# A decoder layer that streams its weights: raw slots lent by x's region, lower bounds beside slab 0, products of zeros first, x's high parts ahead of slabs 1 to 3

## The chip, the cores and the metric

The kernel runs on the 8 cores of one Trainium2 chip. Each core computes its own rows: 32 positions of the prompt and up to two decode sequences of 4 tokens, 40 rows in all. The cores don't talk to each other, and each reads all weights. The metric is the device time of the slowest core, in microseconds (us).

## What is computed

One layer of a hybrid decoder (model width 2048, 256 prompt positions, 8 decode sequences of 4 tokens, everything in float32):

```python
u = rms_norm(x, norm_g) @ w_in                      # 5632 columns: q f i g (1024 each), q k v (1024, 256, 256)
ka = (1 - lb) * sigmoid(-f);  log_f = log(max(lb, 1e-20) + (1 - lb) * sigmoid(f))
oa, state = hgrn2_scan(silu(q), log_f, ka, i)       # 8 heads, state 128 x 128
ob = softmax(q k' / 8 + bias, with sinks) v         # 16 heads, 4 key heads, window 128
x = x + concat([rms_norm(oa) * silu(g), ob]) @ w_out
h = rms_norm(x, norm_ffn)
x = x + (silu(h @ w_gate) * (h @ w_up)) @ w_down    # inner width 5632
```

`lb`, the lower bounds, come from a softmax over the depth, which is 1.

## The kernel before

Products are made of high and low parts: each float32 operand is split into a high part in the fast 32-bit type and a rest in the same type. Weights arrive as 192 **slabs** of 128 x 2048 floats, 1 MB each, in the order of use. For each slab i

- SP issues the load (`load`, L358) into one of RAW = 5 slots of `raw`, after the low part of slab i - 5 is done (`low_done`);
- ACT copies it into `wh` (`high`, L503), one of 3 slots, once PE has used the slab 3 before (`used`);
- DVE subtracts into `wl` (`low`, L789), also one of 3;
- PE multiplies x's parts by the high part, then by the low part, and counts `used`.

Slab 0 comes in four pieces (L362, L496). Every engine runs one loop over the slabs; what else it has to do for the layer hangs in its function `at(i)` or `before(i)`, ahead of slab i's own work. So the place of an operation is written out by hand as a slab number, and each engine runs its list in order.

The slabs: 0 to 43 are w_in, by groups of 4 (f0, f1, then kv mixed with qb0, i0 with qb1, i1 with qa0 and qa1, then g0, g1); f, kv and i are multiplied with two tiles of 128 rows (own rows, and the positions before them), 24 products a slab; the others with the 104-row tile `own_s` of own high and low rows, 8 products. Slabs 44 to 59 are w_out (S_O = 44), 60 to 147 gate and up (S_FFN = 60), 148 to 191 w_down.

Names: `x_high` (L508) and `x_low` (L801) split x after its gain (L794), four quarters of two tiles, beside slabs 0 to 3. `reg_x` holds x's parts until slab 33 (the last of i1, `end("i1")` = 34), later `inner` at its front and `mix` behind it; POOL zeroes their unused rows at slab 37 (L459). The lower bounds: POOL fetches them (L414), DVE subtracts at slab 5 (L874), ACT takes Exp at slab 6 (L535), five DVE operations at slab 7 (L877 to L881), then POOL writes them out (L435) and reads them back broadcast over the partitions, twice 512 KB (L438), into `one_lb` and `floor_lb`. DVE's decay arithmetic at slabs 11 and 12 (L899 to L902) reads them. Sigmoids of f (L525, L526) are made by ACT at slabs 9 and 10, scaled by the root mean squares, which need the squares of x (L543) at slabs 7 and 8 and a product of PE ahead of slab 7 (L1200). Between slabs 34 and 47 ten rounds of decay sums (PE L1239, L1309, L1321; ACT L663, L669; DVE L987, L1000, L1009) run between the slabs. `k_til` and `k_hat` (L924, L927) are made at slab 44; `first_state` (PE, slab 47) and the head outputs (PE, slab 49) follow. In the feed-forward part ACT and DVE do a sum, a sigmoid and products for each block of 4 slabs.

Of the kernel before, what the change touches and what calls it, by code (L numbers as in the profile page):

```python
# [26 lines left out]
F32 = mybir.dt.float32  # L27
F32R = mybir.dt.float32r
ALU = mybir.AluOpType
# [4 lines left out]
P = 128  # L34
# [6 lines left out]
LOW = 64  # L41
# [72 lines left out]
UNITS = 2 * len(LEVELS)  # L114
DECAY = ((0, 5), (3, 6))
TILES = {"f0": (0, 1), "f1": (2, 3), "kv": (0, 5), "i0": (4, 2), "i1": (0, 5)}
# [86 lines left out]
def layer_kernel(nc, x_a, x_b, n_a, n_b, cache_k, cache_v, state_in, gains_d, heads_d, lower_d, sinks_d, table_d, weights,  # L203
# [5 lines left out]
    with ExitStack() as ctx:  # L209
# [3 lines left out]
        raw = sb("raw", [P, RAW, SLAB])  # L213
        wh = sb("wh", [P, WH, SLAB], F32R)
        wl = sb("wl", [P, WL, SLAB], F32R)
        reg_x = sb("reg_x", [P, 4 * D], F32R)
# [43 lines left out]
        mix = reg_x[:, NF * STAT:(NF + KD) * STAT].rearrange("p (k t) -> p k t", k=KD)  # L260
# [3 lines left out]
        def quarters(first, second):  # L264
# [57 lines left out]
            pool_outs seq_dve seq_act seq_pool""".split()  # L322
        s = {n: ctx.enter_context(nc.semaphore(n)) for n in names}
        raw_in = [ctx.enter_context(nc.semaphore(f"raw_in{i}")) for i in range(RAW)]
# [24 lines left out]
        def _(sp):  # L349
# [4 lines left out]
            def load(i):  # L354

                if i >= RAW:
                    sp.wait_ge(low_done, i - RAW + 1)
                sp.dma_start(raw[:, i % RAW, :], weights[i]).then_inc(raw_in[i % RAW], 16)  # L358
# [50 lines left out]
        def _(pool):  # L409
# [3 lines left out]
            pool.wait_ge(x_in[1], 16)  # L413
# [3 lines left out]
            pool.dma_start(sink[:, 0:1], sinks_d).then_inc(s["sink_in"], 16)  # L417
            pool.dma_start(first, c_first).then_inc(s["first_c"], 16)
# [9 lines left out]
            pool.wait_ge(s["xl_done"], 8)  # L428
            nc.gpsimd.memset(own_s[:, :, OWN:LOW].bitcast(F32), 0.0).then_inc(s["own_rest"], 1)
# [3 lines left out]

            pool.wait_ge(s["lb_small"], 1)
            pool.dma_start(bass.AP(lb_rows.tensor, 0, [[P, 8], [1024, 2], [1, P]]), lbs[:, 0:2, :]).then_inc(s["lb_out"], 16)  # L435
            pool.wait_ge(s["lb_out"], 16)
            for n, to in enumerate((one_lb, floor_lb)):
                pool.dma_start(to, bass.AP(lb_rows.tensor, 1024 * n, [[0, P], [1, 1024]])).then_inc(s["lb_in"], 16)  # L438
# [10 lines left out]
            def at(i):  # L449
# [7 lines left out]
                if i == 37:  # L457
                    pool.wait_ge(s["used"], end("i1"))
                    nc.gpsimd.memset(reg_x[:, 0:(NF + KD) * STAT].rearrange("p (k t) -> p k t", k=NF + KD)[:, :, OWN:LOW].bitcast(F32), 0.0)\  # L459
                        .then_inc(s["x_zero"], 1)  # L460
# [10 lines left out]
                if i == 46:  # L471
                    pool.wait_ge(s["lv_turned"], UNITS)
                    pool.wait_ge(s["diag_done"], 2)
                    pool.wait_ge(s["k_hat_done"], 1)
                    pool.dma_start(x2[0:OWN, :], n_a[0:OWN, :]).then_inc(s["own_in"], 16)
                n, j = divmod(i - S_FFN - 18, 8)
# [13 lines left out]
        def _(act):  # L490
# [7 lines left out]
            def high(i):  # L498

                act.wait_ge(raw_in[i % RAW], 16 * (i // RAW + (i % RAW > 0)))  # L500
                if i >= WH:
                    act.wait_ge(s["used"], i - WH + 1)
                nc.scalar.activation(wh[:, i % WH, :], raw[:, i % RAW, :], ACT.Copy).then_inc(high_done, 1)  # L503
# [25 lines left out]
            def at(i):  # L529
                if i == 5:  # L530
                    act.wait_ge(s["xh_done"], 8)
                    nc.scalar.activation(own_s[:, :, 0:OWN], xh[0][:, :, 0:OWN].bitcast(F32), ACT.Copy).then_inc(s["own_high"], 1)
                if i == 6:
                    act.wait_ge(s["lb_sub"], 1)
                    nc.scalar.activation(lbs[:, 0, :], lbs[:, 0, :], ACT.Exp).then_inc(s["lb_exp"], 1)  # L535
# [21 lines left out]
                if i == 17:  # L557
                    act.wait_ge(s["used"], end("kv"))
                    nc.scalar.activation(kv_a[:, :], bank[0][:, :], ACT.Copy, scale=rs[:, 0:1]).then_inc(s["kv_done"], 1)
# [183 lines left out]
                if 0 <= c < NC and j == 0:  # L743
                    act.wait_ge(s["inner_t"], c + 1)
                    act.wait_ge(s["x_zero"], 1)
# [15 lines left out]

            for i in range(N_SLABS):
                if i:
                    at(i)
                    high(i)
# [829 lines left out]
```

## Time and profile before

| | us |
|---|---|
| median of 3 runs | 711.66 (706.98 to 725.0) |
| the profiled execution, as a run | 710.32 |
| its span, slowest core (7) | 708.5 |
| spans of the cores | 701.0 to 708.5 |
| busy on core 7: PE, DVE, ACT, POOL | 560.1, 561.1, 468.1, 19.4 |
| HBM read | 210.97 MB |

The span runs from a core's first to its last instruction. Busy time of an engine counts its instructions only, not waits. The granted clock of TensorE is given as a share of full speed; the DMA share is the mean busy share of the core's 16 DMA engines. In a timeline each row is an instruction or a run of equal ones, with start and duration, its output and inputs, and in brackets how long the engine was idle ahead of it and what ended that.

### The profile page before, as it was taken

The numbers are of one execution on the slowest core, as the hardware profiler recorded it, in microseconds if no ns is written. First come the engines' busy times: TensorE is split into PE (matmuls) and PEld (weight loads), VectorE is DVE, ScalarE is ACT, GpSimd is POOL, SyncE is SP. The second block draws the span as 40 slices with busy tenths as digits, with TensorE's granted clock in tenths as the row PEclk, the third lists the DMA queues.
The fourth block names the chain that finished last, engine by engine and source line by source line (L and its number), as shares of the span: only waits on it lengthen the run. The fifth ranks groups of instructions, "written<-read, shape, count | busy, mean of one in ns | idle before, by whom it ended". The sixth has DMA issues, their size and how long they took to land.

```text
span 708.5 us, 6386 instructions; the slowest of 8 cores (701.0 to 708.5 us)
## 1 busy us (share of the span) xinstructions
PE 560.1 (79%) x2295; PEld 361.7 (51%) x2295; DVE 561.1 (79%) x440; ACT 468.1 (66%) x410; POOL 19.4 (3%) x34
## 2 busy tenths in 40 slices
PE   3999799999888897877897866767767768676675
PEld 2787466876555655544564533434434444343343
DVE  3754798786958968989897888887888878777778
ACT  3659576675849576786666576676767666656665
POOL 1201000000000000000000000000000000000000
PEclk9999899999968897999889899999999989999999
DMA  8999769987747769999999999999999999999993
GB/s 229 308 337 315 232 203 317 307 288 226 262 174 214 238 225 297 321 341 344 337 329 329 328 332 337 346 341 334 339 343 346 339 335 332 335 342 344 339 339 125
DMA packets 34503, 213.39 MB, mean 301 GB/s; under 512 B 5773, under 2 KB 6477, under 8 KB 9976
## 3 DMA queue, kind: packets, MB, share of 16 engines
q1 hardware_dynamic: 32744, 207.23, 87.8%
q0 software_dynamic: 1728, 5.76, 3.0%
q8 instruction: 18, 0.29, 0.2%
q14 instruction: 13, 0.11, 0.1%
HBM read 210.97 MB, written 2.90 MB: 302 GB/s over the span
## 4 chain that ended last, share of the span: by engine, by line
DMA 39%; DVE 24%; PE 20%; ACT 9%; issue 7%; SPq 1%; POOL 0%; DVEq 0%; ACTq 0%
DMA raw<-in_weights 35%; DVE wl L789 18%; ACT wh L503 7%; PE bank L1155 5%; PE bank L1170 3%; PE bank L1159 3%; DMA reg_h<-lb_rows 2%; PE bank L1167 1%; PE bank L1193 1%; PE bank L1219 1%; DMA lb_rows<-parts 1%; PE bank L1181 1%; DVE reg_s L1062 1%; PE bank L1178 1%; PE bank L1343 1%
## 5 line engine op out<-in xcount | busy, mean ns | idle before, releaser
L789 DVE TENSOR_TENSOR wl<-raw,wh 128x2048 fp32r<-128x2048 f32 x192 | 438.3, 2290 | 102.4 <-ACT wh L503 98.1
L503 ACT ACTIVATE wh<-raw 128x2048 fp32r<-128x2048 f32 x191 | 364.8, 1914 | 155.4 <-DMA raw<-in_weights 130.0
L1170 PE MATMUL bank<-wl,own_s 128*104 128x512 f32 x448 | 137.2, 430 | 76.3 <-DVE wl L789 75.6
L1170 PEld LDWEIGHTS bank<-wl,own_s 128*104 128x104 f32 x448 | 73.7, 180 | 136.2 <-DVE wl L789 115.8
L1167 PE MATMUL bank<-wh,own_s 128*104 128x512 f32 x448 | 134.7, 425 | 2.6 <-ACT wh L503 2.2
L1167 PEld LDWEIGHTS bank<-wh,own_s 128*104 128x104 f32 x448 | 76.4, 179 | 37.2 <-ACT wh L503 8.5
L1155 PE MATMUL bank<-wh,reg_x 128*128 128x512 f32 (+1 forms) x320 | 81.9, 410 | 12.8 <-ACT wh L496 10.3
L1155 PEld LDWEIGHTS bank<-wh,reg_x 128*128 128x128 f32 (+1 forms) x320 | 60.2, 190 | 31.1 <-ACT wh L496 10.3
L1181 PE MATMUL bank<-wl,reg_x 128*104 128x512 f32 x176 | 53.1, 426 | 28.3 <-DVE wl L789 28.2
L1178 PE MATMUL bank<-wh,reg_x 128*104 128x512 f32 x176 | 50.9, 412 | 6.1 <-DVE ga L807 5.8
L1181 PEld LDWEIGHTS bank<-wl,reg_x 128*104 128x104 f32 x176 | 28.2, 176 | 51.2 <-DVE wl L789 43.9
L1159 PE MATMUL bank<-wl,reg_x 128*128 128x512 f32 (+1 forms) x160 | 39.7, 390 | 0.0
L1178 PEld LDWEIGHTS bank<-wh,reg_x 128*104 128x104 f32 x176 | 28.8, 174 | 20.1 <-DVE ga L807 6.2
L1159 PEld LDWEIGHTS bank<-wl,reg_x 128*128 128x128 f32 (+1 forms) x160 | 28.9, 181 | 7.7
L1193 PE MATMUL bank<-wl,reg_x 128*104 128x512 f32 x64 | 19.1, 422 | 9.3 <-DVE wl L789 9.2
L1190 PE MATMUL bank<-wh,reg_x 128*104 128x512 f32 x64 | 19.5, 429 | 2.8 <-DVE reg_x L1046 2.8
L1193 PEld LDWEIGHTS bank<-wl,reg_x 128*104 128x104 f32 x64 | 10.5, 177 | 17.2 <-DVE wl L789 14.1
L516 ACT ACTIVATE parts<-bank 40x512 f32<-40x512 f32 x28 | 16.5, 589 | 2.6 <-PE bank L1170 2.2
L663 ACT ACTIVATE qb<-bank 104x512 f32<-104x512 f32 x10 | 6.0, 600 | 15.1 <-PE bank L1239 15.0
L1190 PEld LDWEIGHTS bank<-wh,reg_x 128*104 128x104 f32 x64 | 11.1, 183 | 8.4 <-DVE reg_x L1046 3.5
L987 DVE TENSOR_TENSOR reg_h<-qa,qb 104x512 f32<-104x512 f32 x10 | 6.9, 686 | 7.5 <-PE bank L1309 4.3
L807 DVE TENSOR_TENSOR ga<-bank,parts 40x512 f32<-40x512 f32 x13 | 8.8, 677 | 0.1
(269 smaller groups left out, 359.3 us busy)
## 6 DMA issues: line engine op xcount, KB each, us to landing
raw<-in_weights SPq DMA_DIRECT2D x191, 1024.0 KB, 11.1
reg_h<-in_x_a SPq DMA_DIRECT2D x4, 256.0 KB, 9.6
raw<-in_weights SPq DMA_DIRECT2D x4, 256.0 KB, 8.5
reg_h<-in_x_b SPq DMA_DIRECT2D x4, 256.0 KB, 10.4
reg_s<-in_state_in POOLq DMA_DIRECT2D x2, 512.0 KB, 6.3
sample_state<-reg_s POOLq DMA_DIRECT2D x2, 512.0 KB, 10.3
qa<-in_n_a SPq DMA_DIRECT2D x1, 512.0 KB, 20.3
qb<-in_n_a SPq DMA_DIRECT2D x1, 512.0 KB, 22.1
```

Source lines behind the costliest of these rows:

```text
L503: nc.scalar.activation(wh[:, i % WH, :], raw[:, i % RAW, :], ACT.Copy).then_inc(high_done, 1)
L516: nc.scalar.activation(parts[0:OWN, n % 2, :], bank[b][LOW:STAT, :], ACT.Copy).then_inc(s["lo_done"], 1)
L789: tt(wl[:, i % WL, :], raw[:, i % RAW, :], wh[:, i % WH, :].bitcast(F32), ALU.subtract).then_inc(low_done, 1)
L807: ins = tt(to, bank[b][0:OWN, :], parts[0:OWN, n % 2, :], ALU.add)
L1155: mm(out[t], x[t][:, 4 * q + k, rows[t]], hi[:, k, :], start=(q == 0 and k == 0 and x is xh), stop=False)
L1159: ins = mm(out[t], xh[t][:, 4 * q + k, rows[t]], lo[:, k, :], start=False, stop=(q == 3 and k == 3))
L1167: mm(bank[b][0:STAT, :], own_s[:, slot[4 * q + k], :], hi[:, k, :], start=(q == 0 and k == 0), stop=False)
L1170: ins = mm(bank[b][0:STAT, :], own_s[:, slot[4 * q + k], :], lo[:, k, :], start=False, stop=(q == 3 and k == 3))
L1178: mm(bank[n][0:STAT, :], stat, hi[:, n, :], start=first, stop=False)
L1181: ins = mm(bank[n][0:STAT, :], stat, lo[:, n, :], start=False, stop=False)
L1190: mm(bank[n][0:STAT, :], stat[:, 4 * half + k, :], hi[:, k, :], start=False, stop=False)
L1193: ins = mm(bank[n][0:STAT, :], stat[:, 4 * half + k, :], lo[:, k, :], start=False, stop=(half == 1 and k == 3))
```

## The change

- **Raw slots**: from slab 39 on, three more slots (`raw_more`, 24 KB a partition) lie over the first three quarters of `reg_x`. The first load into them waits for `used` of slab 33. They are not refilled from slab 69 (MORE_TO) on. `mix` moves behind them; the reset of `inner`'s unused rows moves to slab 69.
- **Lower bounds**: the fetch comes first on POOL, the subtraction and Exp ahead of all x work, the five DVE operations after x_low of the first tile. The writing out follows at once, the broadcast reads come behind x's last low part. The two tables `first` and `sums` wait for x's third quarter.
- **Products of zeros**: PE runs 36 products of 128 x 128 by 128 x 512 zeros (in `own_s`, zeroed by DVE) into bank 7 ahead of slab 0.
- **x's high parts** come ahead of the slab's own high part at slabs 1 to 3.
- **Banks**: kv's first tile goes to bank 6 instead of 0, and PE no longer waits for the first sigmoids at slab 8.
- **Places on DVE**: silu of qa's second half 40 to 39, its products and sums 40 to 41, k_til 44 to 45, k_hat 44 to 47.

```diff
+DRY_RUNS = 36
+MORE, MORE_FROM, MORE_TO = 3, end("i1") + RAW, S_FFN + 9
+def raw_slots():
+    free, slots, before, count, uses = [], [], [], [], {}
+    for i in range(N_SLABS):
+        if i < RAW:
+            free.append((i, None))
+        if i == MORE_FROM:
+            free[0:0] = [(RAW + n, None) for n in range(MORE)]
+        slot, last = free.pop(0)
+        while slot >= RAW and i >= MORE_TO:
+            slot, last = free.pop(0)
+        slots.append(slot)
+        before.append(last)
+        uses[slot] = uses.get(slot, 0) + (i > 0)
+        count.append(uses[slot])
+        free.append((slot, i))
+    return slots, before, count
+RAW_SLOT, RAW_BEFORE, RAW_COUNT = raw_slots()
-TILES = {"f0": (0, 1), "f1": (2, 3), "kv": (0, 5), "i0": (4, 2), "i1": (0, 5)}
+TILES = {"f0": (0, 1), "f1": (2, 3), "kv": (6, 5), "i0": (4, 2), "i1": (0, 5)}
...
+        with nc.sbuf_tensor("raw_more", [P, MORE, SLAB], F32) as raw_more:
+            pass
         reg_x = sb("reg_x", [P, 4 * D], F32R)
...
-        mix = reg_x[:, NF * STAT:(NF + KD) * STAT].rearrange("p (k t) -> p k t", k=KD)
+        mix = reg_x[:, MORE * SLAB:MORE * SLAB + KD * STAT].rearrange("p (k t) -> p k t", k=KD)
+        dry = own_s[:, :, :].rearrange("p k t -> p (k t)")[:, 0:BLK]
...
             def load(i):
-                if i >= RAW:
-                    sp.wait_ge(low_done, i - RAW + 1)
-                sp.dma_start(raw[:, i % RAW, :], weights[i]).then_inc(raw_in[i % RAW], 16)
+                if RAW_BEFORE[i] is not None:
+                    sp.wait_ge(low_done, RAW_BEFORE[i] + 1)
+                if i == MORE_FROM:
+                    sp.wait_ge(s["used"], end("i1"))
+                sp.dma_start(raw_of(i), weights[i]).then_inc(raw_in[RAW_SLOT[i]], 16)
...
@@ gpsimd @@
-            pool.wait_ge(x_in[1], 16)
             pool.dma_start(lbs[:, 0, :], bass.AP(lower_d.tensor, 0, [[P, 8], [1, P]])).then_inc(s["lower_in"], 16)
...
+            pool.wait_ge(s["lb_small"], 1)
+            pool.dma_start(bass.AP(lb_rows.tensor, 0, [[P, 8], [1024, 2], [1, P]]), lbs[:, 0:2, :]).then_inc(s["lb_out"], 16)
+            pool.wait_ge(x_in[5], 16)
             pool.dma_start(first, c_first).then_inc(s["first_c"], 16)
             pool.dma_start(sums_f, c_sums).then_inc(s["sums_in"], 16)
...
             pool.wait_ge(s["xl_done"], 8)
+            pool.wait_ge(s["lb_out"], 16)
+            for n, to in enumerate((one_lb, floor_lb)):
+                pool.dma_start(to, bass.AP(lb_rows.tensor, 1024 * n, [[0, P], [1, 1024]])).then_inc(s["lb_in"], 16)
+            pool.wait_ge(s["dry_done"], 1)
             nc.gpsimd.memset(own_s[:, :, OWN:LOW].bitcast(F32), 0.0).then_inc(s["own_rest"], 1)
...
                 if i == 37:
-                    nc.gpsimd.memset(reg_x[:, 0:(NF + KD) * STAT].rearrange("p (k t) -> p k t", k=NF + KD)[:, :, OWN:LOW].bitcast(F32), 0.0)\
-                        .then_inc(s["x_zero"], 1)
+                    nc.gpsimd.memset(mix[:, :, OWN:LOW].bitcast(F32), 0.0).then_inc(s["x_zero"], 1)
+                if i == MORE_TO:
+                    pool.wait_ge(low_done, MORE_TO)
+                    nc.gpsimd.memset(inner[:, :, OWN:LOW].bitcast(F32), 0.0).then_inc(s["x_zero"], 1)
+                    pool.wait_ge(s["x_zero"], 2)
@@ scalar @@
+            act.wait_ge(s["lb_sub"], 1)
+            nc.scalar.activation(lbs[:, 0, :], lbs[:, 0, :], ACT.Exp).then_inc(s["lb_exp"], 1)
             for i in range(N_SLABS):
                 if i:
                     at(i)
-                    high(i)
                     if i < 4:
                         x_high(2 * i)
                         x_high(2 * i + 1)
+                    high(i)
@@ vector @@
+            def lower_bounds():
                         x_low(2 * i + t)
+                        if i == 0 and t == 0:
+                            lower_bounds()
...
-                if i == 44:
+                if i == 45:
                     dve.wait_ge(s["mixl_done"], 1)
...
+                if i == 47:
                     dve.wait_ge(s["k_til_done"], 1)
...
-                if i in (34, 40):
-                    silu(0, (i - 34) // 6, qa, s["qa_done"])
+                if i in (34, 39):
+                    silu(0, (i - 34) // 5, qa, s["qa_done"])
...
-                if i in (34, 40):
-                    j = (i - 34) // 6
+                if i in (34, 41):
+                    j = (i - 34) // 7
                 if i == 40:
+                    dve.wait_ge(s["qa_done"], 2)
                     dve.wait_ge(s["wb_done"], 1)
...
+            nc.vector.memset(dry.bitcast(F32), 0.0).then_inc(s["dry_set"], 1)
             nc.vector.memset(krs[:, :, :], 1.0)
+            dve.wait_ge(s["lower_in"], 16)
+            tt(lbs[:, 0, :], lbs[:, 0, :], lbs[:, 0, :], ALU.subtract).then_inc(s["lb_sub"], 1)
             dve.wait_ge(s["gains_in"], 16)
@@ tensor @@
+            def dry_runs():
+                pe.wait_ge(s["dry_set"], 1)
+                for n in range(DRY_RUNS):
+                    ins = mm(bank[7][:, :], dry[:, 0:P], dry, start=True, stop=True)
+                ins.then_inc(s["dry_done"], 1)
...
+            dry_runs()
             for i in range(N_SLABS):
...
                     if name == "kv" and q == 0:
-                        pe.wait_ge(s["z_sig"], 2)
                         pe.wait_ge(s["line_copied"], 2)
```

## Rows read from the trace of the kernel before

**Rows 1.** Spans and mean granted clock of the cores.
```profile
core 7: 708.5 us, clock 0.944
```

**Rows 2.** Stretches: length, busy us of engines (instructions), PE clock, DMA share, GB/s.
```profile
10.00:70.00 60.00, 57.21 (x234) 43.84 (x235) 36.37 (x37) 39.21 (x47) 9.47 (x16) 1.00 1.01 324
170.00:280.00 110.00, 95.19 (x484) 64.34 (x482) 89.33 (x94) 73.80 (x105) 3.89 (x5) 0.84 0.70 229
280.00:320.00 40.00, 31.86 (x126) 19.23 (x126) 37.61 (x34) 31.91 (x33) 0.00 (x0) 0.96 0.98 329
320.00:700.00 380.00, 277.88 (x1057) 166.21 (x1055) 312.47 (x202) 253.48 (x165) 2.68 (x3) 0.96 0.99 335
```

**Rows 3.** Timeline, slabs 51 to 76: start, us, instruction, count, [idle before, releaser].
```profile
262.18 6.68 DVE L789 TENSOR_TENSOR wl<-raw,wh 128x2048 fp32r<-128x2048 f32 x3
...
269.19 2.27 DVE L789 TENSOR_TENSOR wl<-raw,wh 128x2048 fp32r<-128x2048 f32 x1
...
296.95 2.27 DVE L789 TENSOR_TENSOR wl<-raw,wh 128x2048 fp32r<-128x2048 f32 x1
...
306.71 2.29 DVE L789 TENSOR_TENSOR wl<-raw,wh 128x2048 fp32r<-128x2048 f32 x1
...
320.92 4.48 DVE L789 TENSOR_TENSOR wl<-raw,wh 128x2048 fp32r<-128x2048 f32 x2
...
336.02 1.91 ACT L503 ACTIVATE wh<-raw 128x2048 fp32r<-128x2048 f32 x1 [1.32 <-DMA raw<-in_weights]
```

**Rows 4.** DMA issues from 200 to 240, then 300 to 320 us: last number, us to landing.
```profile
raw<-in_weights SPq DMA_DIRECT2D x7, 1024.0 KB, 5.0
raw<-in_weights SPq DMA_DIRECT2D x7, 1024.0 KB, 10.5
```

**Rows 5.** Timelines, slab 8 to the decay arithmetic: core 7, core 0, core 4.
```profile
53.32 1.90 ACT L503 ACTIVATE wh<-raw 128x2048 fp32r<-128x2048 f32 x1
...
68.13 2.29 DVE L789 TENSOR_TENSOR wl<-raw,wh 128x2048 fp32r<-128x2048 f32 x1 [1.82 <-ACT wh L503]
...
75.21 1.22 DVE L899 TENSOR_TENSOR reg_h<-reg_h,reg_l 128x1024 f32<-128x1024 f32 x1 [4.78 <-DMA reg_h<-lb_rows]
...
55.90 1.92 ACT L503 ACTIVATE wh<-raw 128x2048 fp32r<-128x2048 f32 x1 [1.12 <-DMA raw<-in_weights]
...
70.73 2.29 DVE L789 TENSOR_TENSOR wl<-raw,wh 128x2048 fp32r<-128x2048 f32 x1 [1.82 <-ACT wh L503]
...
75.78 1.22 DVE L899 TENSOR_TENSOR reg_h<-reg_h,reg_l 128x1024 f32<-128x1024 f32 x1 [2.76 <-DMA reg_h<-lb_rows]
...
57.28 1.91 ACT L503 ACTIVATE wh<-raw 128x2048 fp32r<-128x2048 f32 x1 [1.82 <-DMA raw<-in_weights]
...
74.64 1.23 DVE L899 TENSOR_TENSOR reg_h<-reg_h,reg_l 128x1024 f32<-128x1024 f32 x1 [0.25 <-DMA reg_h<-lb_rows]
```

**Rows 6.** Timeline of DVE, then PE, at the start of the kernel.
```profile
10.36 0.69 DVE L794 TENSOR_TENSOR reg_h<-reg_h,gains 128x512 f32<-128x512 f32 x1 [4.23 <-DMA reg_h<-in_x_b]
...
12.49 6.17 PE L1155 MATMUL bank<-wh,reg_x 128*128 128x512 f32 x14 [0.95 <-DVE reg_x L801]
...
27.66 3.93 PE L1155 MATMUL bank<-wh,reg_x 128*128 128x512 f32 x16 [1.48 <-DVE reg_x L801]
```

**Rows 7.** Timeline of DVE, then PE, around slabs 40 to 46.
```profile
213.03 0.69 DVE L987 TENSOR_TENSOR reg_h<-qa,qb 104x512 f32<-104x512 f32 x1 [4.32 <-PE bank L1309]
...
227.22 1.28 DVE L924 SCALAR_TENSOR_TENSOR reg_s<-reg_h,const,reg_l 128x1024 f32<-128x1024 f32 x1
...
231.21 0.73 PE L1321 MATMUL bank<-lv_t 128*40 128x40 f32 x8 [2.33 <-DVE kv_b L1009]
...
241.62 1.16 PE L1181 MATMUL bank<-wl,reg_x 128*104 128x512 f32 x4 [1.03 <-DVE wl L789]
```

**Rows 8.** The stretch from 198 to 216 us on core 7, then on core 1.
```profile
198.00:216.00 18.00, 16.90 (x58) 10.82 (x56) 11.69 (x15) 7.77 (x13) 2.04 (x3) 0.53 0.40 138
198.00:216.00 18.00, 16.82 (x102) 11.62 (x103) 15.41 (x19) 11.81 (x21) 2.04 (x3) 0.91 0.52 183
```

## What the change does to the time

> **What bounds the kernel now.** I read the page first, then busy time in long stretches, then the timelines of DVE, ACT and PE where the stretches change character, and last the DMA issues. A slab is 1 MB of weights; ACT makes its high part, DVE its low part (L789), PE multiplies both. The profiled execution spans 708.5 us on its slowest core [rows 1] and took 710.3 us as a run. That is 1.3 us under the median shown (711.66) and inside its spread, so I forecast from 710.3.
>
> The stretches are in [rows 2]. From 320 us to 700 us the DMA share is 0.99: the kernel streams weights at 335 GB/s, so a slab takes 1.0486 MB / 335 GB/s = 3.13 us, and DVE (312 of 380 us) and PE have slack. From 170 to 280 us the share is 0.70 although DVE and PE are nearly full: compute is the limit there and about 33 us of DMA time is lost. From 10 to 70 us the share is full as well (1.01). Since the last stretch is a stream, the end moves by what is regained of DMA time lost before it, and by nothing else.
>
> **Three more raw slots.** A load is issued when the low part of the slab that last held its slot is done. Today that is the slab 5 earlier; with 8 slots it is 8 earlier, from slab 42 to about slab 70. The first three extra loads wait for slab 33's products instead, which end within 1 us of the old gate. The compute line up to slab 71 does not wait for weights, so it stays where it is, and the loads move up against it. Walk them, counting the low parts from slab 0 [rows 3]: low parts 51, 52 and 53 run back to back from 262.18 us, so low part 51 ends at about 264.5. Load 59 is issued there instead of at 271.5 (low part 54). A load lands 5.0 us after issue where the queue is empty and 10.5 us after where it is full [rows 4]: load 59 lands at 269.5. From there the queue stays full for eleven slabs, and load 70 lands near 269.5 + 11 x 3.13 = 304. Its gate allows that (low part 62 ends at 299.2; plus 5.0 is 304.2).
>
> Then the new wait: slots of x's region aren't refilled from slab 69 on, because inner is to lie there. So load 71 takes slab 66's slot as it does today: low part 66 ends at 306.71 + 2.29 = 309.0, and the load lands at 314. The DMA queues stand still for some 6 us. Loads 72 to 75 follow low parts 67 to 70 and land 5 us after each: low part 70 ends at about 323.1, load 75 lands at 328.2. Low part 71 ends at 325.4; load 76 lands at 328.2 + 3.13 = 331.3. Today ACT takes slab 76 at 336.0, released by its DMA. That is a gain of 4.7. Beyond it DVE needs 2.6 us a slab with all its other work (312 us for the 121 slabs of the last stretch), against 3.13 for a load, so the stream does not break again. Bounds: 0 if all is handed back at slab 69, 3 x 3.13 = 9.4 if nothing is. I take 4.8.
>
> **Lower bounds made early.** Today DVE reaches the decay arithmetic (L899) after low part 10, and waits for the broadcast rows: 4.78 us on core 7, 2.76 on core 0, 0.25 on core 4 [rows 5]. The change issues these two 512 KB transfers once x is split, at about slab 3's products, instead of after slab 7's low part. That wait goes. But between 10 and 70 us the DMA share is full, so 1 MB put ahead of slabs 7 and 8 makes them 3.13 us late. Is there room? On core 0 ACT waits for slab 8 today (1.12 us, 55.90), on core 4 too (1.82 us, 57.28); on core 7 ACT starts on it at 53.32 with no wait. From there to the end of low part 10 a fixed chain runs (root of the mean square, four sigmoids of block 0, slab 9, four sigmoids of block 1, slab 10): 73.0 - 55.9 = 17.1 us on core 0, 70.4 - 53.3 = 17.1 on core 7. So L899 would start at 55.9 + 3.1 + 17.1 = 76.1 on core 0 (now 75.8), 77.5 on core 4 (now 74.6), and at most 73.5 on core 7 (now 75.2). Gains and losses cancel over cores; on the slowest one 2 us is possible. I take 0, with 4.8 as one bound (all hidden) and -2.9 as the other. The wait for the rows becomes a wait for slabs 7 and 8.
>
> The Trainium skill says the same of the cause: Trainium Kernel Development and Optimization, section Key Constraints, has the DMAs issued from SP, ACT and POOL share the same 16 engines and interleave, so another issuing engine saves only issue time. By that the front gives nothing; by the bare wait of core 7 it would give 4.8. The full share in the stretch agrees with the page.
>
> The instructions of the lower bounds themselves (one subtract, Exp, five small DVE operations) fall where DVE waits 4.23 us for x's second tile today [rows 6]; ahead of the first x gain there now stands a wait for a POOL transfer. I price it at under 1 us on slab 0. Nothing queued behind it is on the path: PE stands idle 1.48 us before slab 2 and DMA decides from slab 6. POOL's two tables move behind x's third quarter, long before PE reads them at slab 5: 0.
>
> **Zero products; x before slabs 1 to 3.** PE runs slab 0's first 14 products in 6.17 us, 0.43 each, and slab 2's 16 in 3.93, 0.23 each: half clock, then full. The 36 zero products need only a small DVE memset, and I let them start at 1.3 us. All at 0.43 they end at 16.8; with the first 15 or so slow, as in slab 0, they end near 12.5, where x's second tile is split anyway. Slab 0 is then done 2 us sooner, or at worst 1.5 us later. With x's high parts ahead of the slab's own, PE starts slab 2 about 1.5 us earlier. Both end in the wait for slabs 7 and 8: 0. Bounds 0 and 2 us. Without that cover they would be worth those 2.
>
> **kv in bank 6.** Takes a wait on the first sigmoids off PE at slab 8, worth under 0.5 us and hidden behind the same transfers: 0.
>
> **Work moved on DVE, slabs 39 to 47.** Slab 40 loses four small DVE operations, but DVE idles behind it, 4.32 us for PE: 0 [rows 7]. k_til (1.28 us) and k_hat, of the same size, leave slab 44. Their price is 2.33 us of PE waiting at L1321 for a mask that stands behind them. k_hat returns before slab 47, so DVE is level again by then and only part stays: PE's wait at slab 46 (1.03 us) goes, and the head products start about 0.9 us earlier. Bounds 0 and 2.3; I take 0.9. It moves all gates of the walk above together. The reset of own rows of inner (POOL, slab 69) precedes its reader by five slabs: 0.
>
> **Sum.** 4.8 + 0 + 0 + 0.9 = 5.7: 710.3 - 5.7 = 704.6, say 704.5, span near 703.
>
> **Rivals.** (A) The early transfers find room: slab 8 not late, L899 starts as soon as low part 10 ends, about 70. Worth up to 4.8 more, plus 1 or 2 us from the earlier start of PE: 699. Against it: full share, and two of three cores already waiting for slab 8. (B) The slots' lead is handed back wholly at slab 69, or compute between 70 and 80 can't follow: slots 0, front 0, leaving 0.9 and 709.5. The walk speaks against it, though ACT, which also writes sigmoids there, was not walked separately. (C) Slots keep nearly all their lead (compute line earlier at 66 than I hold): 9.4 + 0.9, 700. (D) Slower: the wait for slabs 7 and 8 lets PE's clock fall. Half clock over a stretch full of products costs half of it: in the 18 us from 198, core 7 ran at 0.53 and got 58 products through, core 1 at 0.91 got 102 [rows 8]. An episode of 10 us behind slab 8 costs 5, with core 4's 2.9 that is 7.9 against my 5.7: 712.5. It decides once the front loses over 5.7 us. (E) The change is A, C and fewer half-clock episodes on the slowest core together: 696.
>
> **Chances.** Forecast 0.50 (own range 702 to 707), A 0.15, B 0.12, C 0.10, D 0.07, E 0.06. The range that leaves out at most 2 in 10, between A's upper cases and B's: 698 to 710. A measurement of this kernel tells about 2% from no change, 14 us. Faster by that (below 697.4): 0.08, from E and the edges of A and C. Slower: 0.03, the far end of D. Within: 0.89.
>
> **What the new profile would show.** L899 starts with no DMA wait, while ACT's wait for slab 8 grows by about 3 us on most cores; the start of L899 stays between 73 and 77.5. DMA share from 170 to 280 us rises from 0.70 to about 0.78. A hole of some 6 us in the queues near 305 us, and the stream unbroken from about 328. Slab 76 taken by ACT near 331 on core 7's line, less what the front moved. L1321 without its 2.33 us wait. I am wrong if slabs 7 and 8 land on time, if ACT waits for weights before slab 70, or if the lead of slab 76 is far from 5 us.

## The result and the profile after

The kernel after takes 715.64 us (median of 13 runs, 712.67 to 729.6) against 708.91 for the kernel before (13 runs): the ratio is 1.0081, 95% interval 1.0061 to 1.010. That is within 2%, but slower, where 0.8% faster had been forecast, and outside the range of 698 to 710. In some executions the cores of one die are slower at a lower clock; the ratios and the means below leave these out, the medians don't. The profiled execution after took 712.87 us. Its spans answer to [rows 1]; core 0 is the slowest, and core 7, whose line the prediction walked, stands at 710.4:

```profile
core 0: 711.1 us, clock 0.955
core 7: 710.4 us, clock 0.951
```

The start differs first. SyncE's issues on core 0, kernel before (start, us, line, transfer):

```profile
7.33 0.71 SPq L358 DMA_DIRECT2D raw<-in_weights  x1
8.09 0.74 SPq L352 DMA_DIRECT2D reg_h<-in_x_a  x1
8.87 0.65 SPq L352 DMA_DIRECT2D reg_h<-in_x_b  x1
9.55 0.45 SPq L358 DMA_DIRECT2D raw<-in_weights  x1
...
11.34 5.07 SPq L358 DMA_DIRECT2D raw<-in_weights  x3
```

The same of the kernel after:

```profile
6.95 0.66 SPq L384 DMA_DIRECT2D reg_h<-in_x_b  x1
16.12 0.33 SPq L392 DMA_DIRECT2D raw<-in_weights  x1
16.49 0.43 SPq L384 DMA_DIRECT2D reg_h<-in_x_a  x1
16.96 0.43 SPq L384 DMA_DIRECT2D reg_h<-in_x_b  x1
17.44 2.00 SPq L392 DMA_DIRECT2D raw<-in_weights  x1
19.48 0.53 SPq L384 DMA_DIRECT2D reg_h<-in_x_a  x1
20.06 0.45 SPq L384 DMA_DIRECT2D reg_h<-in_x_b  x1
27.99 0.81 SPq L392 DMA_DIRECT2D raw<-in_weights  x2
```

Between 7.6 and 16.1 us SyncE issues nothing. It stands at slab 1's load, and x's last two quarters stand behind it. What it waits for is seen in the chain of work that ended last in the first 40 us of core 0 after (start, us, what):

```profile
13.80 2.30 DVE wl L828
...
16.12 7.58 DMA raw<-in_weights
...
23.73 1.92 ACT wh L541
```

The low part of slab 0 (L828, 13.80 to 16.10) releases the load of slab 1. In the kernel before slabs 1 to 4 wait for nothing. The cause is in `raw_slots()`: slots come onto the free list one at a time, one at each of slabs 0 to 4, while each slot that was handed out goes to the end of the same list. At slab 1 the list is [0 (used by slab 0), 1 (unused)], and the first is taken. So slab 1 waits for slab 0, slab 3 for slab 1, slab 5 for slab 2 and slab 7 for slab 3 (slabs 2, 4, 6 and 8 get the unused slots), and only from slab 9 on does each take the slot of the one 5 back. The DMA queues run dry; windows of core 0 after (columns as in [rows 2]):

```profile
10.00:20.00 10.00, 7.73 (x33) 5.70 (x31) 6.17 (x7) 3.80 (x7) 0.59 (x1) 1.00 0.44 163
10.00:70.00 60.00, 50.18 (x206) 39.75 (x205) 30.66 (x29) 28.83 (x34) 8.99 (x13) 0.91 0.91 288
```

and the same of core 0 before:

```profile
10.00:20.00 10.00, 8.66 (x24) 6.32 (x24) 4.88 (x5) 4.85 (x7) 2.87 (x5) 1.00 1.00 316
10.00:70.00 60.00, 54.42 (x223) 41.76 (x224) 34.97 (x36) 37.24 (x45) 10.15 (x16) 1.00 1.00 314
```

A DMA share of 0.91 for 1.00 over 60 us is 5.4 us lost. It arrives at slab 8 and at the decay arithmetic (L899 before, L938 after). Timeline of core 0 after, for [rows 5], core 0:

```profile
64.13 1.91 ACT L541 ACTIVATE wh<-raw 128x2048 fp32r<-128x2048 f32 x1 [1.02 <-DMA raw<-in_weights]
...
81.15 1.22 DVE L938 TENSOR_TENSOR reg_h<-reg_h,reg_l 128x1024 f32<-128x1024 f32 x1
```

ACT takes slab 8 at 64.13 instead of 55.90, and the decay arithmetic starts at 81.15 instead of 75.78. Its own wait for DMA is gone, as forecast, and the start is 5.0 us later than the 76.1 forecast. Of slab 8's 8.2 us the forecast held 3.1; with the order of the slots mended (e1 below) ACT takes slab 8 on this core at 60.27, so 3.9 us are the order's.

The later stretches, core 7 after, for [rows 2]:

```profile
170.00:280.00 110.00, 95.14 (x478) 62.66 (x478) 85.28 (x92) 69.94 (x103) 3.01 (x5) 0.84 0.76 259
280.00:320.00 40.00, 33.49 (x137) 21.20 (x135) 38.09 (x34) 32.61 (x34) 0.00 (x0) 0.96 0.79 279
311.00:317.00 6.00, 5.94 (x25) 3.78 (x23) 5.97 (x6) 3.97 (x5) 0.00 (x0) 1.00 0.08 12
```

The extra slots do their work: the share from 170 to 280 us rises from 0.70 to 0.76. But from 280 to 320 it falls from 0.98 to 0.79, with a hole (0.08 over six microseconds) where load 71 waits, as forecast. So 6.6 us of DMA time come in and 7.6 go out, on a core whose compute line runs 5.8 us late at slab 71.

### The profile page after: what moved, and what is told of

Read it like the earlier page. It is cut to its first block, busy times and chain, and to the rows that moved or that the text cites. A ratio compares the mean times of both kernels' runs of the same rounds, so it can differ in the third digit from the quotient of the medians.

```text
span 711.1 us, 6463 instructions; the slowest of 8 cores (700.8 to 711.1 us)
## 1 busy us (share of the span) xinstructions
PE 562.4 (79%) x2331; PEld 364.3 (51%) x2331; DVE 561.9 (79%) x441; ACT 467.6 (66%) x410; POOL 20.6 (3%) x35
## 4 chain that ended last, share of the span: by engine, by line
DMA 37%; DVE 25%; PE 19%; ACT 12%; issue 7%; SPq 0%; DVEq 0%; ACTq 0%
DMA raw<-in_weights 36%; DVE wl L828 19%; ACT wh L541 9%; PE bank L1206 4%; PE bank L1221 3%; PE bank L1210 2%; PE bank L1218 2%; DMA reg_h<-in_x_b 1%; PE bank L1270 1%; PE bank L1244 1%; DVE reg_s L1103 1%; PE bank L1232 1%; PE bank L1229 0%; PE bank L1241 0%; PE bank L1406 0%
## 5 line engine op out<-in xcount | busy, mean ns | idle before, releaser
L828 DVE TENSOR_TENSOR wl<-raw,wh 128x2048 fp32r<-128x2048 f32 x180 | 410.6, 2288 | 113.3 <-ACT wh L541 106.9
L541 ACT ACTIVATE wh<-raw 128x2048 fp32r<-128x2048 f32 x179 | 341.4, 1913 | 151.0 <-DMA raw<-in_weights 131.8
L1221 PE MATMUL bank<-wl,own_s 128*104 128x512 f32 x448 | 134.9, 424 | 75.3 <-DVE wl L828 74.5
L1221 PEld LDWEIGHTS bank<-wl,own_s 128*104 128x104 f32 x448 | 71.6, 176 | 134.7 <-DVE wl L828 115.8
L1218 PE MATMUL bank<-wh,own_s 128*104 128x512 f32 x448 | 132.2, 418 | 3.1 <-ACT wh L541 3.1
L1218 PEld LDWEIGHTS bank<-wh,own_s 128*104 128x104 f32 x448 | 74.6, 175 | 37.7 <-ACT wh L541 9.1
L1206 PE MATMUL bank<-wh,reg_x 128*128 128x512 f32 (+1 forms) x320 | 80.4, 405 | 8.6 <-ACT wh L541 8.0
L828 DVE TENSOR_TENSOR wl<-raw_more,wh 128x2048 fp32r<-128x2048 f32 x12 | 27.3, 2284 | 4.1 <-ACT wh L541 4.0
L1244 PE MATMUL bank<-wl,reg_x 128*104 128x512 f32 x64 | 19.5, 428 | 8.8 <-DVE wl L828 8.7
L541 ACT ACTIVATE wh<-raw_more 128x2048 fp32r<-128x2048 f32 x12 | 22.7, 1906 | 5.5 <-PE bank L1244 5.5
L1241 PE MATMUL bank<-wh,reg_x 128*104 128x512 f32 x64 | 19.4, 429 | 3.6 <-DVE reg_x L1087 3.6
L700 ACT ACTIVATE qb<-bank 104x512 f32<-104x512 f32 x10 | 6.0, 602 | 12.9 <-PE bank L1290 12.9
```

The lines of the kernel that those rows point to most:

```text
L541: nc.scalar.activation(wh[:, i % WH, :], raw_of(i), ACT.Copy).then_inc(high_done, 1)
L828: tt(wl[:, i % WL, :], raw_of(i), wh[:, i % WH, :].bitcast(F32), ALU.subtract).then_inc(low_done, 1)
L1206: mm(out[t], x[t][:, 4 * q + k, rows[t]], hi[:, k, :], start=(q == 0 and k == 0 and x is xh), stop=False)
L1218: mm(bank[b][0:STAT, :], own_s[:, slot[4 * q + k], :], hi[:, k, :], start=(q == 0 and k == 0), stop=False)
L1221: ins = mm(bank[b][0:STAT, :], own_s[:, slot[4 * q + k], :], lo[:, k, :], start=False, stop=(q == 3 and k == 3))
L1241: mm(bank[n][0:STAT, :], stat[:, 4 * half + k, :], hi[:, k, :], start=False, stop=False)
```

## The experiments

Two views carry them. The first are the runs: median, ratio to the kernel before with its 95% interval, and the mean of the spans of all cores over the runs that the ratio uses, less the same mean of the kernel before on the same chip (which core is slowest changes from run to run, for a reason shown with the last two runs; the mean of the cores moves less). e1 to e4 ran on one chip, e5 to e8 on a second, e9 and e10 on a third. A difference of two means of one chip is uncertain by about 0.7 to 1.2 us (95%), one across chips, taken over the kernel before, by more: e7, almost the same kernel as e1, is 0.9 us lower on the second chip. So e5, e6 and e8 are also compared with e7.

```
run                              median   ratio   interval          mean of cores
e1_slots_filled                  710.53   1.0003  0.9982 to 1.0023   -0.7 us
e2_before_slot_order             718.12   1.0097  1.0065 to 1.0129   +6.5
e3_filled_five_slots             711.93   1.0012  0.9991 to 1.0032   +1.1
e4_filled_dve_places             709.88   0.9980  0.9959 to 1.0000   -0.7
e5_rows_later                    705.99   0.9940  0.9914 to 0.9967   -4.5
e6_handback_later                705.75   0.9951  0.9926 to 0.9977   -3.1
e7_one_zero_product              707.74   0.9976  0.9946 to 1.0006   -1.6
e8_rows_and_handback             704.25   0.9935  0.9905 to 0.9964   -5.4
e9_products_in_the_wait          701.32   0.9892  0.9857 to 0.9927   -6.9
e10_before_products_in_the_wait  706.50   0.9963  0.9941 to 0.9985   -1.5
```

The second is the time at which DVE starts a slab's low part, mean over the eight cores of the profiled execution (us), read off the timelines. Of one execution each, its last rows scatter: e7, which differs from e1 in nothing behind slab 0, is 2 us under it there. At the listed slabs up to 39 e1, e3, e6 and e7 agree within 0.5 us.

```
slab       before  after  e1     e2     e3     e5     e6     e7     e8     e9
1          21.0    23.7   19.4   25.6   19.3   19.2   19.2   19.4   19.4   19.1
8          57.2    64.1   60.5   61.9   60.3   56.0   60.1   60.4   55.6   56.3
12         85.4    89.1   85.5   91.0   85.2   81.1   85.1   85.4   80.6   81.3
39         200.0   203.3  200.0  205.7  200.1  198.0  199.7  199.8  198.0  197.3
191        697.1   699.1  695.9  701.8  697.9  690.5  693.0  693.9  690.1  687.1
71 to 191  376.8   374.4  374.8  375.8  376.7  371.8  370.8  372.7  370.4  370.5
```

**e1 and e2: the order of the slots.** e1 mends the list in the kernel after; e2 puts the unmended order, and nothing else of the change, into the kernel before.

```diff
-    free, slots, before, count, uses = [], [], [], [], {}
+    free, slots, before, count, uses = [(n, None) for n in range(RAW)], [], [], [], {}
     for i in range(N_SLABS):
-        if i < RAW:
-            free.append((i, None))
```

> The changed kernel with one edit: the list of free raw slots holds all five slots before slab 0 instead of getting one more at each of the slabs 0 to 4, so that loads 1 to 4 wait for nothing. Theory A (order of slots): in the changed kernel slab 1 got slab 0's slot and was issued at 16.1 us instead of 7, and this alone makes the front late by 5 us. It expects load 1 issued near 7 us, low part 12 near 85 us on the mean of the cores (changed kernel 86.4 to 91.1, before 84.6 to 86.3), and, with the 2 us lead that the slots kept in the changed kernel, about 706.5 us against 708.9 before. Theory B (the early transfers, the late tables or the zero products cost the front): load 1 early, but low part 12 stays at 88 or later, and the time near 715.

> The kernel before with the changed kernel's order of the five raw slots over the slabs, and nothing else of the change. Theory A: load 1 is issued only near 16 us, low part 12 comes 4 to 6 us late, and the whole kernel takes 713 to 715 us against 708.9. Theory B: the late loads are made up while PE works, because the DMA queues were full anyway; the time stays within 1.5 us of 708.9.

The order alone makes the kernel before 1.0% slower, and without it the kernel after is at the level of the kernel before. SyncE's issue of slab 1's load on core 0 of e2, the first after 7.45 us (7.33 us in the kernel before, 7.36 in e1):

```profile
15.24 0.33 SPq L374 DMA_DIRECT2D raw<-in_weights  x1
```

Slab 12 is 5.6 us late in e2 and still 4.7 us at slab 191. So the whole loss of the change is this one order. But e1 isn't the forecast's 704.5 either, nor the 706.5 expected of it: all other parts together gain 0.7 us in the mean of the cores (uncertain by 0.7, so perhaps nothing) where 5.7 had been summed.

**e3: the mended kernel without extra slots** (`MORE_FROM = N_SLABS`, one number changed).

> The first of these kernels (free list filled), but the three extra slots are never handed out. It prices the slots. Forecast on record: 4.8 us slower than with them. What the trace of the changed kernel showed on core 7 (lead of 2.0 us at slab 76): 2 us slower. Rival, all is handed back when the slots end at slab 69: no difference.

e3 less e1 is what the slots bring: 1.7 us before rounding in the mean of the cores (11 and 12 runs, uncertain by 0.8), and 2.0 at slab 191 of the profiled ones. That is about 2, not 4.8. Where the rest went is in the DMA share. Windows of core 0 before:

```profile
170.00:280.00 110.00, 93.78 (x496) 63.28 (x495) 92.97 (x97) 76.64 (x108) 3.90 (x5) 0.89 0.75 244
280.00:320.00 40.00, 30.36 (x118) 18.14 (x117) 37.60 (x35) 31.21 (x31) 0.00 (x0) 0.96 0.99 331
320.00:345.00 25.00, 20.18 (x86) 12.73 (x85) 23.37 (x22) 17.40 (x13) 0.91 (x1) 0.94 1.00 346
```

and of core 0 of e1:

```profile
170.00:280.00 110.00, 90.86 (x498) 61.23 (x498) 92.83 (x97) 76.63 (x108) 3.00 (x5) 0.94 0.83 274
280.00:320.00 40.00, 29.37 (x120) 17.39 (x118) 37.51 (x35) 32.57 (x31) 0.98 (x1) 1.00 0.83 278
320.00:345.00 25.00, 21.37 (x91) 14.70 (x92) 24.79 (x23) 16.86 (x12) 0.90 (x1) 0.93 0.98 313
```

0.08 of 110 us is 8.8 us won; 0.16 of 40 and 0.02 of 25 are 6.4 and 0.5 given back; 1.9 is left. And in e1, e4 and the kernel after each of the eight cores takes 12.9 us from slab 71's low part to slab 76's, against 13.9 to 15.0 before (14.9 on core 7). The low parts and the work between them take 12.9 us even when no weights are late, so behind the same slab 71 slab 76 can't come more than 1 to 2.1 us earlier, however early its load lands.

**e4: the mended kernel with the DVE work in the places of before** (silu 34 and 40, products 34 and 40, k_til and k_hat at 44).

> The first of these kernels, but silu, its products and sums, k_til and k_hat at the places on DVE where they were before. Forecast on record: 0.9 us slower than with the moves. What the trace of the changed kernel showed (low part 44 earlier by 1.9 us, low part 49 later by 0.8 us against slab 39): 0.5 us faster, or no difference that can be told.

No difference that can be told: -0.7 us in both, uncertain by 0.8. The wait that was to go did go, and others came. TensorE's waits on core 0 of e1 from 224 us (in the kernel before it waited 1.08, then 2.33 at L1321 as in [rows 7], then 0.46 us there):

```profile
224.77 1.17 PE L1219 MATMUL bank<-wl,own_s 128*104 128x512 f32 x4 [1.06 <-DVE wl L826]
229.10 1.18 PE L1230 MATMUL bank<-wl,reg_x 128*104 128x512 f32 x4 [1.15 <-DVE wl L826]
231.10 0.47 PE L1370 MATMUL bank<-lv_t 128*40 128x40 f32 x8 [0.47 <-DVE kv_b L1048]
234.71 1.17 PE L1230 MATMUL bank<-wl,reg_x 128*104 128x512 f32 x4 [2.03 <-DVE wl L826]
```

2.33 became 0.47 (L1370 is the old L1321), but the low parts around it are now late by 1.15 and 2.03. DVE is nearly full here (busy for 12.0 of the 13 us from 222 us); work put elsewhere on it moved the wait and kept the time.

**e5: the broadcast rows behind slab 6's low part**, as about where the kernel before had them, but with lower bounds still made early.

```diff
-            pool.wait_ge(s["lb_out"], 16)
-            for n, to in enumerate((one_lb, floor_lb)):
-                pool.dma_start(to, ...).then_inc(s["lb_in"], 16)
             pool.wait_ge(s["dry_done"], 1)
...
             nc.gpsimd.memset(s_bias, NEG).then_inc(s["bias_set"], 1)
+            pool.wait_ge(low_done, 7)
+            pool.wait_ge(s["lb_out"], 16)
+            for n, to in enumerate((one_lb, floor_lb)):
+                pool.dma_start(to, ...).then_inc(s["lb_in"], 16)
```

> The kernel with the filled free list, but the two broadcast transfers of the lower bounds (1 MB) are issued when the low part of slab 6 is done (about 51 us) instead of behind x's last low part (about 35 us); their small operations stay early. Theory of full queues: 1 MB ahead of slabs 7 and 8 makes these 3.1 us late (mean low part 8 at 60.5 against 57.2 before, measured), which cancels the lower-bound wait removed. Behind slab 6 it expects low part 8 near 57.5, the rows landed by about 67, low part 11 near 76 on the mean of the cores instead of 79.4, and the kernel 3 us faster than with the rows early (0.9958 of it). Rival: slab 8's lateness has another cause (x's split, the zero products, the tables), and low part 8 and the time stay.

This is what tells contention from any other delay of slab 8. In e1 slab 8 is 3.3 us later than before (60.5 for 57.2; 3.13 forecast) and slab 12 is level (85.5 for 85.4). With the two 512 KB transfers behind slab 6 slab 8 comes at 56.0 and slab 12 at 81.1. The decay arithmetic on cores 0 and 7 of e1:

```profile
77.28 1.22 DVE L936 TENSOR_TENSOR reg_h<-reg_h,reg_l 128x1024 f32<-128x1024 f32 x1
...
74.52 1.22 DVE L936 TENSOR_TENSOR reg_h<-reg_h,reg_l 128x1024 f32<-128x1024 f32 x1
```

and of e5:

```profile
70.44 1.22 DVE L938 TENSOR_TENSOR reg_h<-reg_h,reg_l 128x1024 f32<-128x1024 f32 x1
...
69.09 1.22 DVE L938 TENSOR_TENSOR reg_h<-reg_h,reg_l 128x1024 f32<-128x1024 f32 x1
```

No row of either shows a wait for the rows: they land in time in both. What differs is which weights move beside them, and it is worth 3 to 4 us to the end (-4.5 against -0.7 of e1 on another chip, and 2.9 us under e7 on the same one, uncertain by 1.1). The first of the two transfers and ACT's start on slab 6, core 0 of e1:

```profile
30.99 0.56 POOL L465 DMA_DIRECT2D reg_l<-lb_rows  x1
...
48.09 1.91 ACT L539 ACTIVATE wh<-raw 128x2048 fp32r<-128x2048 f32 x1 [4.07 <-DMA raw<-in_weights]
```

and ACT's start on slab 6, core 0 of e5:

```profile
43.92 1.90 ACT L541 ACTIVATE wh<-raw 128x2048 fp32r<-128x2048 f32 x1
```

SyncE issued slab 6's load at 21.7 us in both, and slab 7's at 27.7, ahead of e1's rows. Issued first, they were still held up: the rows of e1 delay loads that are already under way, from slab 6 on, not only those issued behind them. By the Trainium skill (Trainium Kernel Development and Optimization, section Key Constraints) DMAs of all issuing engines share the same 16 engines and interleave; e1 and e5, whose rows come from POOL and weights from SyncE, agree.

**e6: the slots given back at slab 73 instead of 69** (`MORE_TO = S_FFN + 13`; `inner` isn't written before slab 74, but for the reset of its unused rows, which moves along).

> The kernel with the filled free list, and the slots of x's region are given back at slab 73 instead of 69 (inner is first written at slab 74). Theory of the hand-back: the queues stand still behind load 70 until low part 66 is done; with four more slabs the gates stay 8 (then 7) back until about slab 77, compute gains on the loads in between, and slab 76's lead over five slots grows from 1.2 us on the mean (334.0 against 335.2) by 2 us or more; the kernel is 2 to 3 us faster. Rival: the lead is lost to the time from issue to landing with several loads under way, and to slower transfers later; under 1 us.

The mean of the cores falls by 2.4 us against e1 on another chip, by 1.6 against e7 on the same one (uncertain by 0.9). Windows of core 7 of e6:

```profile
280.00:320.00 40.00, 32.67 (x128) 19.65 (x128) 37.50 (x35) 33.11 (x34) 0.00 (x0) 0.96 1.00 334
311.00:317.00 6.00, 3.97 (x15) 1.80 (x13) 3.74 (x3) 5.97 (x6) 0.00 (x0) 1.00 1.01 344
320.00:345.00 25.00, 20.36 (x85) 13.28 (x84) 24.66 (x23) 18.02 (x13) 1.89 (x2) 0.93 0.79 273
```

From 280 to 320 us the share is 1.00 where core 7 of e1 has 0.83. The hole isn't filled but comes later and smaller: from 320 to 345 us the share is 0.79 for 0.97, as load 78 waits for low part 73. Over five slots the slots bring 4.2 us in the mean of the cores in e6 (e3 against e6 across two chips), or 3.3 (e3 less e1 and e7 less e6, each on one chip), for 1.7 in e1. Slab 76 itself is no earlier in e6 (13.1 us behind slab 71), against the expectation: the lead sits in loads that have landed. On the mean of the cores load 76 lands at 324.2 us in e6, 330.5 in e1, load 78 at 334.4 and 337.5, and slab 85's low part starts at 362.7 for 364.7 (364.6 in e7). With the slots given back at slab 69 loads 77 on wait for low parts 72 on, which are at most 2 us ahead, and the lead is cut to that.

**e7: one product of zeros instead of 36** (`DRY_RUNS = 1`).

> The kernel with the filled free list and one zero product instead of 36. Forecast on record: slab 0 is done up to 2 us later and nothing of it is left at slab 8; low part 12 stays at 85.5 on the mean, time within 0.5 us. Rival: PE's early start carries to slab 12, and this kernel is 1 to 2 us slower.

Slab 1 and slab 12 stand where e1 has them (19.4, and 85.4 for 85.5), and the time is no worse than e1's (-1.6 against -0.7, with overlapping intervals). On the mean of the cores slab 0's products end at 19.5 us in e7, 17.9 in e1 and 19.7 before, but the first product of slab 2 starts at 25.5 in e1 and e7 alike: the 35 products bring 1.6 us on slab 0, and nothing of it is left two slabs on.

**e8: e5, e6 and the old DVE places together**, on the mended kernel.

> Filled free list, rows behind slab 6, slots until slab 73, DVE's places as before the change. If the gains of the first two add, as they should where compute keeps its shift and the stream starts from it, 5 to 6 us under the kernel with the filled list alone, near 703. If the queues are the limit in between, less than the larger of the two.

704.25 us, 0.65% under the kernel before. Against e7, on the same chip, the mean gains 3.9 us (uncertain by 0.9), where e5 gains 2.9 and e6 1.6; across the chips, against e1, it is 4.7 for 3.8 and 2.4. That is less than the sum, the 5 to 6 us expected, but on one chip the gap of 0.6 us is within the noise. In the profiled execution slab 76 is 1.3 us later than in e5 (332.9 for 331.6), but it has four late cores of the kind shown next, and one in between, where e5 has three.

**e9 and e10: products in a wait.** From before to e8, in all these kernels some cores need about 45 us from slab 39's low part to slab 49's, others 50 or 51, and a few something between; which cores do changes from kernel to kernel: 3 and 7 before, 1, 2 and 7 after, 4, 6 and 7 in e1. The late ones show about 17 us at half clock (1.2 of 2.4 GHz) between 190 and 225 us, as core 7 in [rows 8]; those that need 45 to 46.7 us show 3.4 to 10, and the few of 47.0 to 47.6 us 13.7 or 14.5. Core 3 of e8 is a late one (49.9 us). TensorE there, ahead of the stretch:

```profile
191.22 1.18 PE L1219 MATMUL bank<-wl,own_s 128*104 128x512 f32 x4 [0.34 <-DVE wl L828]
194.15 0.48 PE L1288 MATMUL bank<-own_lf,sums 128*104 128x512 f32 x1 [1.75 <-ACT qb L700]
...
196.35 2.04 PE L1216 MATMUL bank<-wh,own_s 128*104 128x512 f32 x4 [0.20 <-ACT wh L541]
```

and ACT at that time:

```profile
190.17 1.28 ACT L790 ACT_TABLE_LOAD   x1
191.46 0.72 ACT L790 ACTIVATE parts<-qa,rs 40x512 f32<-40x512 f32 x1
192.20 1.28 ACT L700 ACT_TABLE_LOAD   x1
193.50 0.60 ACT L700 ACTIVATE qb<-bank 104x512 f32<-104x512 f32 x1
```

TensorE waits 1.75 us behind ACT's two table loads, and 2.2 us after the wait four products take 2.04 us instead of 1.18. e9 fills this wait in e8, e10 in the kernel before:

```diff
+                if i == 39:
+                    pe.wait_ge(s["sum_done"], 4)
+                    for n in range(8):
+                        mm(bank[1][0:PAIR, :], sums01[:, LOW:LOW + PAIR], own_lf[:, 0:BLK], start=True, stop=True)
                 if 0 <= i - 34 < UNITS:
                     level_sums(i - 34)
```

> The kernel e8_rows_and_handback, with eight products of 512 columns more, whose result nobody reads, put ahead of the level sums at slab 39, where TensorE waits 1.1 to 1.8 us for ScalarE's two table loads (in e8 near 193 to 197 us). Theory 'the wait': this wait is what starts the stretch of 17 us at half clock that four to five of the eight cores show there; then with it filled the stretches between 190 and 225 us shrink to 3.4 to 6.8 us on all cores, slab 49's low part starts 45.0 to 45.4 us after slab 39's on each of them instead of 49.8 to 50.3 on some, and the slowest core ends 3 to 4 us earlier, near 701. Rival 'not the wait': the stretch begins at some cores whatever TensorE does in these 2 us; some cores still take 50 us, and the time stays within 1 us of e8's 704.3. Rival 'dearer': the eight products, 3.3 us if the clock is already at half when they run, delay the level sums by 1 to 2 us on each core, and the time is 705 to 706.

> The kernel before, with the same eight products and nothing else, so that what they do doesn't hang on the other edits. Theory 'the wait': no core shows more than 7 us of half clock between 190 and 225 us, slab 39 to slab 49 is 45 to 46 us on all, the time 3 to 5 us under that of before (706 to 708). Rival 'not the wait': some cores keep 49.7 to 51 us, and the time is that of before within 1 us.

Core 3 of e9:

```profile
193.49 1.17 PE L1219 MATMUL bank<-wl,own_s 128*104 128x512 f32 x4 [0.56 <-DVE wl L828]
194.50 2.01 PE L1469 MATMUL bank<-own_lf,sums 128*104 128x512 f32 x8
196.35 0.39 PE L1288 MATMUL bank<-own_lf,sums 128*104 128x512 f32 x1
```

The eight products take 2.01 us and delay nothing. The window 195 to 230 us of the slowest cores here, core 3 of e8:

```profile
195.00:230.00 35.00, 30.16 (x145) 20.28 (x144) 27.36 (x32) 22.86 (x35) 2.04 (x3) 0.71 0.77 254
```

and core 4 of e9, its worst:

```profile
195.00:230.00 35.00, 29.44 (x153) 20.27 (x152) 29.35 (x36) 22.85 (x35) 2.04 (x3) 0.80 0.69 242
```

No core of e9 or e10 has more than 10.2 us of half clock between 190 and 225 us, and slab 39 to 49 takes 44.6 to 47.9 us on all sixteen, where e8 has four cores of 49.9 to 50.3 and one of 47.5. That all would come to 45 was too much. e9 takes 701.32 us, 1.1% under the kernel before, the fastest of all; e10 gains 0.37%, interval 0.15 to 0.59%. In the ten kernels without the products 31 of 80 profiled cores are late ones, in the two with them none of 16. So the wait does start the long stretches, though not all of the half clock: up to 10 us of it remain on a core, where e10's expectation had at most 7, and its gain of 1.5 us in the mean of the cores and 2.6 on the slowest is less than the 3 to 5 expected. e9 and e8 ran on different chips; the gain of 1.4 us between their means is no larger than its uncertainty. The same products at another place, out of the wait, weren't tried.

## Why the prediction was wrong

**The step that failed** is in the part on the slots: "A load is issued when the low part of the slab that last held its slot is done. Today that is the slab 5 earlier; with 8 slots it is 8 earlier, from slab 42 to about slab 70." The rule is right. That it stays "the slab 5 earlier" for all slabs up to 41 was never walked through `raw_slots()`; the first five passes of its loop stand in the diff and give slab 1 the slot of slab 0. The price is 6.5 us in the mean of the cores between e2 and the kernel before on one chip. Between the kernel after and e1 it is 4.4 us (707.96 and 703.60 us, not measured side by side), and 0.8% or 5.5 us by their ratios to the kernel before. A load waits in SyncE's queue, so what stands behind it is late as well: x's last two quarters. No rival had this place. D, the rival on the slow side, had the clock fall behind slab 8. It is lower after, 0.93 for 0.98 from 10 to 70 us on the mean of the cores, but not by the early transfers: e1, which has them too, stands at 0.98.

**Three more raw slots, 4.8: mis-sized, 1.7 measured** (e1 against e3). The loads run as walked: the share from 170 to 280 us rises (0.76 on core 7, 0.79 on core 0, for 0.78), the hole before load 71 is there. Two things are off. The walk compared the landing of load 76 with ACT's start on slab 76 before, and never walked the engines' own 12.9 us from slab 71 to 76. On core 7 only 2.0 can be gained there (14.9 less 12.9), and behind the hand-back the loads follow the low parts. Core 7 of e1, whose slab 71 starts within 0.3 us of before, shows it: load 76 lands at 332.3 us for the 331.3 forecast, ACT takes it at 333.2 when it is free (336.0 before), and DVE starts its low part at 336.4 for 338.0 before, 1.6 us earlier. The loads were somewhat slower than walked, too: 6.4 to 6.6 us for loads 72 to 74 there, and 6.5 and 7.5 for loads 71 and 76 on core 7 after, not the 5.0 of an empty queue. Rival B is half right: of 8.8 us of DMA time won, 6.9 are given back at the hand-back. With the slots given back four slabs later 3.3 to 4.2 come (e6); rival C's 9.4 weren't seen.

**Lower bounds early, 0: right in size and cause, not core by core.** Slab 8 is 3.3 us later for 3.13, and the decay arithmetic starts at 75.6 us on the mean of all cores of e1, 75.5 before. On cores 0, 7 and 4 it starts at 77.28, 74.52 and 73.80, where 76.1, at most 73.5 and 77.5 had been worked out: core 7 is outside its bound, core 4 misses by 3.7 us. And ACT's wait for slab 8 grows by 0.6 us on the mean (0.9 to 1.4), not by 3: the delay begins at slab 6, whose load was issued before the rows (mean wait 2.9 us, 0 before). That 3 to 4 us lay in this term (e5) the bounds held (+4.8), but for the case that the transfers find room ahead of slab 8, rival A. They don't find it there; issued behind slab 6's low part they do.

**Zero products, x before the slabs: 0, right.** The zero products end at 12.2 us on the mean of the cores of e1 (12.5 forecast) and slab 0's products 1.6 to 1.8 us sooner (2 forecast). Slab 1's low part starts 1.6 us earlier in e1 (19.4 for 21.0), but also in e7, so this isn't the zero products' doing; slab 12 doesn't start earlier. x's place and kv in bank 6 weren't tried by themselves.

**Work moved on DVE, 0.9: 0 measured, uncertain by 0.8** (e4 against e1). The wait at L1321 went, and the low parts behind it became late.

**The sum** with what was measured term by term is 1.7 + 0 + 0 + 0, and e1 shows 0.7, uncertain by 0.7. With the order at -4.4 to -6.5 the forecast of 5.7 became a loss; without it the forecast time of 704.5 would still have been missed by 6 us (e1: 710.53).

## What to carry to other kernels

Walk a new allocation rule from its first item, not only over the stretch for which it was made: five passes by hand here were worth more than the walk of slabs 51 to 76. When slots run a stream ahead, look at where they're given back: a lead lasts only until the queue meets the shorter ring, and the engines' own work up to there caps what it brings. In a stretch with a full DMA share a transfer issued early pushes back what the engines need next, even loads issued before it; issue it as late as it can still land in time. Here, behind slab 6's low part, it cost nothing that showed.

## What the runs showed of the hardware

A wait of 1.3 to 1.8 us of TensorE in the midst of dense products was followed on some cores by some 17 us at half clock (1.2 GHz) in which it was busy nearly throughout: 30.16 of 35 us around it on core 3 of e8. Other cores had a wait of 1.1 to 1.8 us there and fell for 3.4 to 6.8 us at a time. A long stretch costs 5 us on its core, and it strikes other cores each time. Eight products whose result nobody reads, in 2.0 us of waiting, took it away. The Trainium skill (TensorE: Matmul & The Clock Gate, section A second HAM failure mode: psum-queue depth-cycling) has the clock fall and rise again in a kernel whose TensorE idles briefly and often between groups of products. The rows of e8 and e9 agree in part: short waits are enough here as well, but a single one of them decided on the long stretch. Why it strikes one core and spares another with the same wait stays open.
